# Building the gate matrix of an expert layer: 48 units ahead instead of 56, products over pairs of groups, low parts and every fourth group's plain rows on GpSimd

## The chip, the cores and the metric

The kernel runs on one core of a Trainium2 chip. The metric is the device time of one execution in microseconds, the median of three runs. Engine names are those of the profile: PE (matmuls), PEld (its weight loads), DVE (VectorE), ACT (ScalarE), POOL (GpSimd), SP (SyncE, which issues the DMAs).

## The reference

Two blocks of two layers each work on 256 tokens of width 1024. The change touches the feed-forward part of the second block's two layers, a product-key mixture of 128 x 128 = 16384 experts:

```python
q = (t @ w_pq).reshape(T, PEER_HEADS, 2, PEER_HALF)
s = jnp.einsum('thpk,hpnk->thpn', q, sub_keys)
top_s, top_i = lax.top_k(s, PEER_TOPK)
...
best_s, best_pos = lax.top_k(cand_s.reshape(T, PEER_HEADS, PEER_TOPK * PEER_TOPK), PEER_TOPK)
gate = jax.nn.softmax(best_s, axis=-1)
u = expert_down[experts]
act = jax.nn.gelu(jnp.einsum('td,thkd->thk', t, u), approximate=False)
wgt = (gate * act).astype(t.dtype)
vv = expert_up[experts]
return jnp.einsum('thk,thkd->td', wgt, vv)
```

Eight heads choose 16 experts each for every token, and the token's output is the sum of their up rows, weighted by gate times activation. All arithmetic is float32.

## The kernel before

No expert is gathered. `peer` computes the activation of all 16384 experts for all tokens, multiplies by a dense matrix of gates (zero where an expert was not chosen), and contracts with all up rows. The work runs in **units** of 128 experts (one value of the first key), 512 KB of weights each. Units 0 to 15 are the query weights `w_pq`, units 16 to 143 (ND = 144) the down rows, units 144 to 271 the up rows. Expert block x is unit 16 + x.

A unit passes through a ring of three buffers (RING). SP loads it into `raw`; ACT rounds it to fp32r (`head`, into `hi`); DVE or POOL subtracts (`rest`, into `lo`: the **low part**); PE multiplies with three products per tile (`down`, 24 matmuls of 128x256). SP may load unit i once the low part of unit i - 3 is there; ACT may start `head(i)` once PE is through with unit i - 3. ACT takes each down result out of PSUM with a Gelu (`take`): for blocks below FIRST = 56 into rows 0 to 55 of `A` [128, 128 blocks, 256 tokens], for the next STAGED = 11 blocks into a side buffer `B`, for the rest into a pair of buffers that DVE multiplies into `A` one unit at a time (`weigh`).

While PE does the query units and the first 56 down units, DVE selects the experts (`choose`, `key_numbers`). The softmax's Exp stands in ACT's order before `take(68)`, four units before the end of those ahead (PQ + FIRST - 4), so DVE waits for it there. PE transposes the picks, and DVE copies them out as i1T, i2T (the two key numbers) and gT (the gate), one column per token and pick.

Then comes the **building stretch**: 64 groups of 4 tokens (GROUP, GROUPS). For each token two 128x128 matrices are made, `hot1` (the row of first-key matches times the gate) and `hot2` (the **plain rows**: second-key matches, 0 or 1), and PE multiplies them into a 128x128 slice of the gate matrix (`gates`, 4 float32 matmuls, which the profile shows as 8 records). Three sets of buffers (HOTS) hold hot1 and hot2, so group g may be built once PE is through with group g - 3. Per group:

- DVE (`gated`): three hot1 rows with one TENSOR_SCALAR each, and all four hot2 rows with one TENSOR_TENSOR of 128x512, whose two inputs are both in SBUF (iota and i2T, broadcast);
- ACT (`gated_last`): the fourth hot1 row, in two activations;
- DVE (`into_a(g - 2)`): multiplies the PSUM gates of group g - 2 into rows 0 to 55 of `A`;
- ACT (`to_a`): after that copies the gates of blocks 56 to 127 to `A`, where no activation is yet; then the PSUM bank is free for group g + 4.

Every sixth group or so PE also does one of the 11 staged down units (`staged_after`), with ACT's `take` and `head` a group later and the low part on DVE (`rest`) four groups later. POOL makes low parts only up to BY_POOL = 75, those of the units ahead; it has nothing in the building stretch. After it one DVE instruction multiplies `B` into the 11 staged rows of `A` (`staged_mult`), and 61 down units follow with the rest on DVE, then the 128 up units (`up`).

All engines run an order written out by hand, one block per engine, with semaphores (`hot1_ready`, `hot2_ready`, `hot1_act`, `w_mm`, `w_read_dve`, `w_read_act`, `psd_read`, `lo_pool`, `lo_dve`). Lines in the functions below: DVE 2173 (hot1), 2176 (hot2), 2184 (`into_a`), 2190 (low part), 2254 (`staged_mult`); ACT 1999 (`head`), 2015 (`take` into B), 2034 and 2036 (`gated_last`), 2041 (`to_a`), 2062 (Exp); POOL 1891 (low part); PE 1910 (`down`), 1931 (`gates`).

Of the kernel before, what the change touches and what calls it, by code (L numbers as in the profile page):

```python
# [20 lines left out]
ALU = mybir.AluOpType  # L21
# [1709 lines left out]
PQ = 16  # L1731
ND = PQ + NE
NU = ND + NE
FIRST = 56
STAGED = 11
GROUP = 4
GROUPS = T // GROUP
HOTS = 3
RING = 3
BY_POOL = PQ + FIRST + RING  # L1740


def staged_after(g):

    n = (g + 1) * STAGED // GROUPS
    return PQ + FIRST + n - 1 if n > g * STAGED // GROUPS else None


ADA_UNIT = PQ + FIRST + STAGED + 8
# [12 lines left out]
def peer(nc, env, l, inp):  # L1762
# [9 lines left out]
    h_hi, h_lo = env["h_hi"], env["h_lo"]  # L1772
    pb = arena(nc, env["X_at"], tag)
    B_at = pb.at[0]
    B = pb("e_b", [P, STAGED, T])
    i1T, i2T, gT = (pb("e_" + n, [P, T]) for n in ("i1T", "i2T", "gT"))
    ngT = pb("e_ngT", [P, GROUPS])
    iota = pb("e_iota", [P, P])
# [44 lines left out]
    with ExitStack() as cx:  # L1823
        ps = cx.enter_context(nc.psum_tensor("e_ps" + str(l), [P, 8, CH], F32))
        names = """in_const in_keys diag_ready hv_ready h_lo_ready norm_mm lo_pool lo_dve unit_done psd_read score_mm sc_copied
            dve_step t_sub t_exp iv_ready picks_mm picks_copied hot1_ready hot2_ready hot1_act dist_ready neg_ready w_mm w_read_dve w_read_act
            staged_mult weighted g_hi_ready g_lo_ready gate_mm gate_ready prod_done x_done out_x in_crow in_ada ada_done""".split()
        S = {n: cx.enter_context(nc.semaphore("e_" + n + str(l))) for n in names}
        raw_in = [Q["raw0"], Q["raw1"], Q["raw2"]]
        psD = lambda n: ps[:, n % 4, 0:T]  # L1830
        psS = lambda i: ps[:, 4 + i % 2, :]
        psW = lambda g: ps[:, 4 + g % 4, :].rearrange("p (k n) -> p n k", k=GROUP)
        psY = lambda t, c: ps[:, 4 + 2 * t + c, :]

        def lo_wait(engine, i):
# [8 lines left out]
        with nc.Block() as block:  # L1844

            @block.sync
            def _(sp):
                n1 = COFF["iota"][0]

                def load(i):  # L1850
                    if i < ND:
                        src = inp["down"][l * ND + i, :, :]
                    else:
                        src = inp["up"][l * NE + (i - ND), :, :]
                    lo_wait(sp, i - RING)
                    sp.dma_start(raw[:, i % RING, :], src).then_inc(raw_in[i % RING], 16)

                sp.dma_start(keys[:, :, :].rearrange("p g t -> p (g t)"), inp["keys"][l, :, :]).then_inc(S["in_keys"], 16)
                sp.dma_start(iota[:, :], inp["consts"][:, n1:n1 + P]).then_inc(S["in_const"], 16)
                for i in range(RING, NU):  # L1860
                    if i == ADA_UNIT:
                        sp.wait_ge(S["staged_mult"], 1)
# [24 lines left out]
            def _(pool):  # L1887
                norm_late(nc, pool, env)
                for i in range(RING, BY_POOL):
                    pool.wait_ge(Q["hi_ready"], i + 1)  # L1890
                    nc.gpsimd.tensor_tensor(lo[:, i % RING, :], raw[:, i % RING, :], hi[:, i % RING, :].bitcast(F32),  # L1891
                                            ALU.subtract).then_inc(S["lo_pool"], 1)
                if more:
                    norm_early(nc, pool, env)

            @block.tensor
            def _(pe):
# [25 lines left out]
                def gates(g):  # L1923

                    pe.wait_ge(S["hot1_ready"], g + 1)
                    pe.wait_ge(S["hot2_ready"], g + 1)
                    pe.wait_ge(S["hot1_act"], g + 1)
                    if g >= 4:
                        pe.wait_ge(S["w_read_act"], g - 3)
                    for k in range(GROUP):  # L1930
                        last = nc.tensor.matmul(ps[:, 4 + g % 4, k * NE:(k + 1) * NE], hot2[:, g % HOTS, k, :], hot1[:, g % HOTS, k, :],  # L1931
                                                start=True, stop=True)
                    last.then_inc(S["w_mm"], 1)
# [53 lines left out]
                pe.wait_ge(S["w_read_act"], GROUPS)  # L1987
                for x in range(NE):
                    up(x)

# [1 line left out]
            def _(act):  # L1992
# [8 lines left out]
                def take(n):  # L2001
# [8 lines left out]
                    elif x < FIRST:  # L2010
                        ins = nc.scalar.activation(A[:, x, :], psD(n), ACT.Gelu)
                    elif x < FIRST + STAGED:
                        if x == FIRST:
                            act.wait_ge(G["x_out"], 16 * (l + 2))
                        ins = nc.scalar.activation(B[:, x - FIRST, :], psD(n), ACT.Gelu)  # L2015
                    else:
                        w = x - FIRST - STAGED
                        if w >= 2:
                            act.wait_ge(S["weighted"], w - 1)
                        ins = nc.scalar.activation(gact[:, w % 2, :], psD(n), ACT.Gelu)  # L2020
# [17 lines left out]
                def to_a(g):  # L2038

                    act.wait_ge(S["w_read_dve"], g + 1)  # L2040
                    nc.scalar.activation(A[:, FIRST:NE, g * GROUP:(g + 1) * GROUP], psW(g)[:, FIRST:NE, :], ACT.Copy).then_inc(S["w_read_act"], 1)

                def weighted_head(x):

                    if x >= 2:
                        act.wait_ge(S["unit_done"], ND + x - 1)
                    if x < FIRST:
                        act.wait_ge(S["w_read_dve"], GROUPS)
                    elif x < FIRST + STAGED:
                        act.wait_ge(S["staged_mult"], 1)  # L2050
# [21 lines left out]
                for g in range(GROUPS):  # L2072
                    if g + 2 < GROUPS:
                        gated_last(g + 2)
                    to_a(g)
# [35 lines left out]
            def _(dve):  # L2111
# [55 lines left out]
                def gated(g):  # L2167
# [3 lines left out]
                    for k in range(GROUP - 1):  # L2171
                        t = g * GROUP + k
                        ins = V.tensor_scalar(hot1[:, g % HOTS, k, :], iota[:, :], i1T[:, t:t + 1], gT[:, t:t + 1], ALU.is_equal, ALU.mult)  # L2173
                    ins.then_inc(S["hot1_ready"], 1)
                    tokens = slice(g * GROUP, (g + 1) * GROUP)
                    V.tensor_tensor(hot2[:, g % HOTS, :, :], iota[:, :].rearrange("p (a n) -> p a n", a=1).to_broadcast([P, GROUP, NE]),  # L2176
                                    i2T[:, tokens].rearrange("p (a n) -> p a n", n=1).to_broadcast([P, GROUP, NE]),
                                    ALU.is_equal).then_inc(S["hot2_ready"], 1)

                def into_a(g):  # L2180

                    dve.wait_ge(S["w_mm"], g + 1)
                    a = A[:, 0:FIRST, g * GROUP:(g + 1) * GROUP]
                    V.tensor_tensor(a, psW(g)[:, 0:FIRST, :], a, ALU.mult).then_inc(S["w_read_dve"], 1)  # L2184

                def rest(i):

# [48 lines left out]
                dve.wait_ge(S["psd_read"], PQ + FIRST)  # L2236
                for g in range(GROUPS):
                    gated(g)
                    if g >= 2:
                        into_a(g - 2)  # L2240
                    n = staged_after(g - 4) if g >= 4 else None
                    if n is not None:
                        rest(n + RING)
                into_a(GROUPS - 2)
                into_a(GROUPS - 1)
                for g in range(GROUPS - 4, GROUPS):
                    n = staged_after(g)
                    if n is not None:
                        rest(n + RING)
                dve.wait_ge(S["w_read_act"], GROUPS)  # L2250
                first = PQ + FIRST + STAGED
                dve.wait_ge(S["psd_read"], first)
                a = A[:, FIRST:FIRST + STAGED, :]
                V.tensor_tensor(a, a, B[:, :, :], ALU.mult).then_inc(S["staged_mult"], 1)
                for n in range(first, ND):
                    weigh(n)
                    rest(n + RING)
# [168 lines left out]
```

## Time and profile before

| | us |
|---|---|
| median of 3 runs | 3223.4 (3216.5 to 3225.3) |
| the profiled execution | 3224.6 |
| its span, first to last instruction | 3222.8 |
| PE busy | 2980.3 (92%) |
| DVE busy | 2309.7 (72%) |
| ACT busy | 1482.4 (46%) |
| POOL busy | 427.2 (13%) |
| building stretch, layer 0 | 1530.4 to 1655.1 |
| building stretch, layer 1 | 2558.0 to 2682.7 |

The two building stretches show in the page's second part as the slices where DMA falls to a quarter of its usual rate while DVE stays at nine tenths: the weights that are loaded there are those of 11 units only. Recorded durations of DVE and POOL overlap a little from one instruction to the next, so that the time one takes in a row of them is read from start to start.

### The profile page before, as it was taken

Reading aid. Unit: us, or ns where it says so; the run is one execution under the profiler, and the core shown is the slowest. Engines: PE = TensorE matmul, PEld = TensorE weight load, DVE = VectorE, ACT = ScalarE, POOL = GpSimd, SP = SyncE. Lnnn points to the kernel's source line nnn. Section 1 sums busy time; section 2 is a strip of 40 time slices with the busy share of each in tenths; the row PEclk is TensorE's granted clock in tenths of the full one; section 3 lists DMA queues with packets and bytes.
Section 4 is the critical chain, followed back from the end, with each engine's and each line's share of the span. In section 5 each row is a group of like instructions: output and inputs, shape, how many; then the busy total and the mean of one; then the engine's idle time right before and its main releaser. Section 6 shows DMA issues by size and latency. Waiting matters only on the chain. (4 is left out here: it accounts for less than half of the span.)

```text
span 3222.8 us, 48883 instructions
## 1 busy us (share of the span) xinstructions
PE 2980.3 (92%) x19366; PEld 2723.4 (85%) x19366; DVE 2309.7 (72%) x4103; ACT 1482.4 (46%) x2298; POOL 427.2 (13%) x250
## 2 busy tenths in 40 slices
PE   6899989989998997999889999998699989999998
PEld 6688889878887886899789988887599879998887
DVE  5868996686899664794976677677489496556665
ACT  3344433434443343445654455553354565445454
POOL 0100000010000000598000000001079600000000
PEclk9899999999999997999999999999699999999999
DMA  6335554543555451455137677773145414556664
GB/s 207 144 125 187 200 189 160 191 162 125 182 197 195 159 190 57 151 179 185 45 125 237 221 244 250 265 268 129 50 162 184 150 47 139 184 180 192 195 193 161
DMA packets 125974, 547.95 MB, mean 170 GB/s; under 512 B 13715, under 2 KB 17972, under 8 KB 101300
## 3 DMA queue, kind: packets, MB, share of 16 engines
q1 hardware_dynamic: 124428, 542.21, 49.2%
q10 hardware_dynamic: 1320, 2.62, 0.5%
q8 instruction: 155, 2.54, 0.3%
q14 instruction: 71, 0.58, 0.1%
HBM read 538.48 MB, written 6.29 MB: 169 GB/s over the span
## 5 line engine op out<-in xcount | busy, mean ns | idle before, releaser
L1910 PE MATMUL e_ps<-k_hhi,q_hi 128*128 128x256 f32 x2304 | 658.6, 286 | 0.1
L1910 PE MATMUL e_ps<-k_hlo,q_hi 128*128 128x256 f32 x2304 | 653.9, 284 | 0.0
L1910 PE MATMUL e_ps<-k_hhi,q_lo 128*128 128x256 f32 x2304 | 653.5, 284 | 0.0
L2190 DVE TENSOR_TENSOR q_lo<-q_raw,q_hi 128x1024 fp32r<-128x1024 f32 x394 | 482.5, 1225 | 185.5 <-ACT q_hi L1999 184.5
L1999 ACT ACTIVATE q_hi<-q_raw 128x1024 fp32r<-128x1024 f32 x538 | 564.0, 1048 | 6.3 <-DMA q_raw<-down 3.1
L738 DVE TENSOR_TENSOR k_wlo<-k_raw,k_whi 128x2048 fp32r<-128x2048 f32 x158 | 360.4, 2286 | 146.6 <-ACT k_whi L565 146.5
L1910 PEld LDWEIGHTS e_ps<-k_hhi,q_hi 128*128 128x128 f32 x2304 | 445.1, 193 | 0.5 <-DVE k_hlo L2217 0.5
L1910 PEld LDWEIGHTS e_ps<-k_hlo,q_hi 128*128 128x128 f32 x2304 | 444.8, 193 | 0.0
L1910 PEld LDWEIGHTS e_ps<-k_hhi,q_lo 128*128 128x128 f32 x2304 | 444.1, 193 | 0.0
L565 ACT ACTIVATE k_whi<-k_raw 128x2048 fp32r<-128x2048 f32 x158 | 300.7, 1910 | 251.8 <-DMA k_raw<-ws 95.6
L1891 POOL TENSOR_TENSOR q_lo<-q_raw,q_hi 128x1024 fp32r<-128x1024 f32 x144 | 370.0, 2580 | 80.3 <-ACT q_hi L1999 79.9
L1944 PE MATMUL e_ps<-q_hi,e_ghi 128*128 128x512 f32 x1024 | 315.5, 389 | 2.9 <-DVE e_glo L2209 2.9
L1944 PE MATMUL e_ps<-q_lo,e_ghi 128*128 128x512 f32 x1024 | 315.4, 389 | 0.0
L1944 PE MATMUL e_ps<-q_hi,e_glo 128*128 128x512 f32 x1024 | 315.1, 389 | 0.0
L423 PE MATMUL f_psA<-k_hhi,k_whi 128*128 128x256 f32 x1024 | 297.6, 291 | 14.2 <-DVE k_wlo L738 14.2
L423 PE MATMUL f_psA<-k_hlo,k_whi 128*128 128x256 f32 x1024 | 292.6, 286 | 0.0
L423 PE MATMUL f_psA<-k_hhi,k_wlo 128*128 128x256 f32 x1024 | 292.5, 286 | 0.0
L2053 ACT ACTIVATE e_ghi<-e_a 128x256 fp32r<-128x256 f32 x256 | 106.9, 418 | 339.5 <-PE e_ps L1944 339.5
L1944 PEld LDWEIGHTS e_ps<-q_hi,e_ghi 128*128 128x128 f32 x1024 | 192.0, 188 | 43.1 <-issue 3.6
L1944 PEld LDWEIGHTS e_ps<-q_lo,e_ghi 128*128 128x128 f32 x1024 | 192.2, 188 | 40.1
L1944 PEld LDWEIGHTS e_ps<-q_hi,e_glo 128*128 128x128 f32 x1024 | 192.2, 188 | 39.9
L423 PEld LDWEIGHTS f_psA<-k_hhi,k_whi 128*128 128x128 f32 x1024 | 199.7, 195 | 16.8 <-issue 16.5
(349 smaller groups left out, 5454.7 us busy)
## 6 DMA issues: line engine op xcount, KB each, us to landing
k_raw<-ws SPq DMA_DIRECT2D x180, 1024.0 KB, 4.8
q_raw<-down SPq DMA_DIRECT2D x288, 512.0 KB, 3.5
q_raw<-up SPq DMA_DIRECT2D x256, 512.0 KB, 4.2
k_x<-ada SPq DMA_DIRECT2D x48, 512.0 KB, 3.7
e_ada<-ada SPq DMA_DIRECT2D x48, 512.0 KB, 4.9
out<-k_x SPq DMA_DIRECT2D x3, 1024.0 KB, 4.2
k_x<-out SPq DMA_DIRECT2D x3, 1024.0 KB, 6.8
k_x<-x SPq DMA_DIRECT2D x2, 1024.0 KB, 6.6
```

The costliest lines, as they stand in the source:

```text
L423: last = nc.tensor.matmul(psA[:, n % 4, f * T:(f + 1) * T], w[:, c:c + P], x[:, kt, :], start=kt == 0 and i == 0, stop=kt == KT - 1 and i ...
L565: nc.scalar.activation(w_hi[:, g % NW, :], raw[:, g % NRAW, :], ACT.Copy).then_inc(G["hi_ready"], 1)
L738: V.tensor_tensor(w_lo[:, g % NRAW, :], raw[:, g % NRAW, :], w_hi[:, g % NW, :].bitcast(F32), ALU.subtract).then_inc(G["lo_ready"], 1)
L1891: nc.gpsimd.tensor_tensor(lo[:, i % RING, :], raw[:, i % RING, :], hi[:, i % RING, :].bitcast(F32), ALU.subtract).then_inc(S["lo_pool"], 1)
L1910: last = nc.tensor.matmul(psD(n), w, h, start=kt == 0 and i == 0, stop=kt == KT - 1 and i == 2)
L1944: last = nc.tensor.matmul(psY(t, c), g[:, b, tok], w[:, r, c * CH:(c + 1) * CH], start=x == 0 and i == 0, stop=x == NE - 1 and i == 2)
L1999: nc.scalar.activation(hi[:, i % RING, :], raw[:, i % RING, :], ACT.Copy).then_inc(Q["hi_ready"], 1)
L2053: nc.scalar.activation(g_hi[:, x % 2, :], A[:, x, :], ACT.Copy).then_inc(S["g_hi_ready"], 1)
L2190: V.tensor_tensor(lo[:, i % RING, :], raw[:, i % RING, :], hi[:, i % RING, :].bitcast(F32), ALU.subtract).then_inc(S["lo_dve"], 1)
```

## The change

FIRST goes from 56 to 48 and STAGED from 11 to 19: eight more down units of each layer are done inside the building stretch and eight fewer ahead of it, so the same 83 units are through when it ends. The products of gates and activations (`into_a`) and the copies (`to_a`) go by pairs of groups, 32 instead of 64, with the rows of staged units that are already taken counted in (`rows_in_a`, 48 rising to 65): a staged unit's Gelu is split at token CUT, the earlier tokens going to `B`, the later ones straight to `A`. `staged_mult` becomes 19 instructions of 24 to 256 elements, 2776 together, instead of one of 2816. The low parts that the building stretch makes go from DVE (11) to POOL (19), and POOL also makes the hot2 rows of every group with g % 4 == 3, with four TENSOR_SCALARs of 128x128, each of one SBUF tensor input and a column of scalars.

```diff
-FIRST = 56
-STAGED = 11
+FIRST = 48
+STAGED = 19
...
+PAIRS = GROUPS // 2
...
-BY_POOL = PQ + FIRST + RING
+BY_POOL = PQ + FIRST + STAGED + RING
...
+STAGED_IN = [g for g in range(GROUPS) if staged_after(g) is not None]
+CUT_PAIR = [min(PAIRS, (g + 4) // 2) for g in STAGED_IN]
+CUT = [2 * GROUP * p for p in CUT_PAIR]
+CUT_AT = [sum(CUT[:k]) for k in range(STAGED + 1)]
+def rows_in_a(p):
+    return FIRST + sum(c <= p for c in CUT_PAIR)
...
-        psW = lambda g: ps[:, 4 + g % 4, :].rearrange("p (k n) -> p n k", k=GROUP)
+        psW = lambda p: ps[:, 4 + 2 * (p % 2):6 + 2 * (p % 2), :].rearrange("p b (k n) -> p n (b k)", k=GROUP)
...
-                for i in range(RING, BY_POOL):
+                for i in range(RING, PQ + FIRST + RING):
+                    rest(i)
+                pool.wait_ge(S["in_const"], 16)
+                pool.wait_ge(S["picks_copied"], 3)
+                for g in range(GROUPS):
+                    if g % 4 == 3:
+                        pool.wait_ge(S["w_mm"], g - HOTS + 1)
+                        for k in range(GROUP):
+                            t = g * GROUP + k
+                            ins = nc.gpsimd.tensor_scalar(hot2[:, g % HOTS, k, :], iota[:, :], i2T[:, t:t + 1], None, ALU.is_equal)
+                        ins.then_inc(S["hot2_pool"], 1)
+                    n = staged_after(g - 3) if g >= 3 else None
+                    if n is not None:
+                        rest(n + RING)
...
-                    pe.wait_ge(S["hot2_ready"], g + 1)
+                    if g % 4 == 3:
+                        pe.wait_ge(S["hot2_pool"], g // 4 + 1)
+                    else:
+                        pe.wait_ge(S["hot2_ready"], 3 * (g // 4) + g % 4 + 1)
                     pe.wait_ge(S["hot1_act"], g + 1)
                     if g >= 4:
-                        pe.wait_ge(S["w_read_act"], g - 3)
+                        pe.wait_ge(S["w_read_act"], (g - 4) // 2 + 1)
...
-                        ins = nc.scalar.activation(B[:, x - FIRST, :], psD(n), ACT.Gelu)
+                        k = x - FIRST
+                        ins = nc.scalar.activation(B[:, CUT_AT[k]:CUT_AT[k + 1]], psD(n)[:, 0:CUT[k]], ACT.Gelu)
+                        if CUT[k] < T:
+                            ins.then_inc(S["b_part"], 1)
+                            ins = nc.scalar.activation(A[:, x, CUT[k]:T], psD(n)[:, CUT[k]:T], ACT.Gelu)
...
+                def to_a(p):
+                    act.wait_ge(S["w_read_dve"], p + 1)
+                    n = rows_in_a(p)
+                    nc.scalar.activation(A[:, n:NE, p * 2 * GROUP:(p + 1) * 2 * GROUP], psW(p)[:, n:NE, :], ACT.Copy).then_inc(S["w_read_act"], 1)
...
+                    if g % 4 == 3:
+                        return
...
+                def into_a(p):
+                    dve.wait_ge(S["w_mm"], 2 * p + 2)
+                    n = rows_in_a(p)
+                    dve.wait_ge(S["psd_read"], PQ + n)
+                    a = A[:, 0:n, p * 2 * GROUP:(p + 1) * 2 * GROUP]
+                    V.tensor_tensor(a, psW(p)[:, 0:n, :], a, ALU.mult).then_inc(S["w_read_dve"], 1)
...
                     gated(g)
-                    if g >= 2:
-                        into_a(g - 2)
-                    n = staged_after(g - 4) if g >= 4 else None
-                    if n is not None:
-                        rest(n + RING)
+                    if g >= 3 and g % 2:
+                        into_a((g - 3) // 2)
...
-                a = A[:, FIRST:FIRST + STAGED, :]
-                V.tensor_tensor(a, a, B[:, :, :], ALU.mult).then_inc(S["staged_mult"], 1)
+                for k in range(STAGED):
+                    a = A[:, FIRST + k, 0:CUT[k]]
+                    V.tensor_tensor(a, a, B[:, CUT_AT[k]:CUT_AT[k + 1]], ALU.mult).then_inc(S["staged_mult"], 1)
```

DVE's order in the middle of the building stretch of layer 0, before (e_hot_12769 is hot1, e_hot_12770 hot2, e_a `A`, q_lo the low part):

```order
L2173 TENSOR_SCALAR e_hot_12769<-e_iota_12768,e_i1T_12764,e_gT_12766 128x128 x3
L2176 TENSOR_TENSOR e_hot_12770<-e_iota_12768,e_i2T_12765 128x512
L2184 TENSOR_TENSOR e_a_12771<-e_ps,e_a_12771 128x56x4
L2190 TENSOR_TENSOR q_lo<-q_raw,q_hi 128x1024
L2173 TENSOR_SCALAR e_hot_12769<-e_iota_12768,e_i1T_12764,e_gT_12766 128x128 x3
L2176 TENSOR_TENSOR e_hot_12770<-e_iota_12768,e_i2T_12765 128x512
```

And after the change, where groups 29, 30 and 31 are built:

```order
L2216 TENSOR_SCALAR e_hot_12769<-e_iota_12768,e_i1T_12764,e_gT_12766 128x128 x3
L2221 TENSOR_TENSOR e_hot_12770<-e_iota_12768,e_i2T_12765 128x512
L2231 TENSOR_TENSOR e_a_12771<-e_ps,e_a_12771 128x55x8
L2216 TENSOR_SCALAR e_hot_12769<-e_iota_12768,e_i1T_12764,e_gT_12766 128x128 x3
L2221 TENSOR_TENSOR e_hot_12770<-e_iota_12768,e_i2T_12765 128x512
L2216 TENSOR_SCALAR e_hot_12769<-e_iota_12768,e_i1T_12764,e_gT_12766 128x128 x3
L2231 TENSOR_TENSOR e_a_12771<-e_ps,e_a_12771 128x55x8
```

The product into `A` stands once in two groups and is twice as wide, one hot2 in four is gone, and no low part is left between them.

POOL's order from the end of the units ahead of layer 0, before (what follows the low parts is the next layer's norm):

```order
L1891 TENSOR_TENSOR q_lo<-q_raw,q_hi 128x1024 x72
L1080 TENSOR_SCALAR k_xss<-k_xss 128x2
```

and after:

```order
L1906 TENSOR_TENSOR q_lo<-q_raw,q_hi 128x1024 x64
L1918 TENSOR_SCALAR e_hot_12770<-e_iota_12768,e_i2T_12765 128x128 x4
L1906 TENSOR_TENSOR q_lo<-q_raw,q_hi 128x1024
L1918 TENSOR_SCALAR e_hot_12770<-e_iota_12768,e_i2T_12765 128x128 x4
L1906 TENSOR_TENSOR q_lo<-q_raw,q_hi 128x1024
L1918 TENSOR_SCALAR e_hot_12770<-e_iota_12768,e_i2T_12765 128x128 x4
```

POOL, which stood still in this stretch, now has 16 times four plain rows with 19 low parts between them, so a plain row can stand behind a low part and the other way round.

## Rows read from the trace of the kernel before

**Rows 1.** The page, part 1: busy us (share of the span) xinstructions.
```profile
PE 2980.3 (92%) x19366; PEld 2723.4 (85%) x19366; DVE 2309.7 (72%) x4103; ACT 1482.4 (46%) x2298; POOL 427.2 (13%) x250
```
**Rows 2.** Stretches: length, then each engine busy (count), PE clock, DMA share, GB/s.
```profile
1320.00:1525.00 205.00, 205.00 (x1715) 205.00 (x1714) 153.93 (x460) 100.90 (x149) 176.24 (x70) 1.00 0.54 176
1530.00:1655.00 125.00, 101.51 (x753) 96.25 (x754) 118.56 (x326) 84.58 (x205) 0.00 (x0) 0.93 0.15 47
...
2558.00:2683.00 125.00, 101.79 (x755) 97.11 (x756) 118.45 (x326) 84.58 (x205) 0.00 (x0) 0.93 0.15 47
```
**Rows 3.** The waits in 1526 to 1656 us: us in total, times, longest.
```profile
ACT e_a L2041 <- DVE e_a L2184: 39.4, 53, 3.8
...
DVE e_a L2184 <- PE e_ps L1931: 5.9, 5, 1.6
```
**Rows 4.** The timeline of DVE in the building stretch: start, us, engine, line.
```profile
1543.40 0.85 DVE L2173 TENSOR_SCALAR e_hot<-e_iota,e_i1T,e_gT 128x128 f32<-128x128 f32 x3
1544.16 0.68 DVE L2176 TENSOR_TENSOR e_hot<-e_iota,e_i2T 128x512 f32<-128x512 f32 x1
1544.77 0.38 DVE L2184 TENSOR_TENSOR e_a<-e_ps,e_a 128x224 f32<-128x224 f32 x1
1545.18 1.23 DVE L2190 TENSOR_TENSOR q_lo<-q_raw,q_hi 128x1024 fp32r<-128x1024 f32 x1
1546.32 0.85 DVE L2173 TENSOR_SCALAR e_hot<-e_iota,e_i1T,e_gT 128x128 f32<-128x128 f32 x3
```
**Rows 5.** The timeline of PE: matmuls of a down unit, then three groups' gate matmuls.
```profile
1439.81 0.28 PE L1910 MATMUL e_ps<-k_hhi,q_hi 128*128 128x256 f32 x1
1439.93 0.28 PE L1910 MATMUL e_ps<-k_hlo,q_hi 128*128 128x256 f32 x1
...
1542.00 2.84 PE L1931 MATMUL e_ps<-e_hot,e_hot 128*128 128x128 f32 x24
```
**Rows 6.** The timeline of DVE and POOL in the selection.
```profile
1391.32 0.19 DVE L2157 CAST e_tf<-e_ti 128x64 f32<-128x64 uint32 x1
1391.44 2.39 DVE L2159 CAST e_bf<-e_bx 128x64 f32<-128x64 uint32 x1
1393.87 1.22 DVE L2162 TENSOR_TENSOR e_hots<-e_bf,e_iota 128x1024 f32<-128x1024 f32 x1
1395.12 3.31 DVE L2164 TENSOR_TENSOR e_hots<-e_hots,e_tf 128x1024 f32<-128x1024 f32 x1
...
1391.38 2.40 POOL L1891 TENSOR_TENSOR q_lo<-q_raw,q_hi 128x1024 fp32r<-128x1024 f32 x1 [0.47 <-ACT q_hi L1999]
```
**Rows 7.** The timeline of DVE and POOL where the first rows are built.
```profile
1526.67 2.49 DVE L2173 TENSOR_SCALAR e_hot<-e_iota,e_i1T,e_gT 128x128 f32<-128x128 f32 x1
...
1526.73 2.35 POOL L1891 TENSOR_TENSOR q_lo<-q_raw,q_hi 128x1024 fp32r<-128x1024 f32 x1
```
**Rows 8.** Groups of instructions, whole span: a DVE search with one input.
```profile
L2129 DVE MAX8 e_tv<-e_sc 128x8 f32<-128x128 f32 x64 | 13.7, 276 | 0.0
```
**Rows 9.** Groups of instructions of POOL, whole span: busy us, mean ns.
```profile
L700 POOL TENSOR_SCALAR f_stat<-f_stat 128x8 f32<-128x8 f32 x8 | 1.6, 199 | 153.9 <-DVE f_stat L848 153.6
...
L708 POOL MEMSET f_ones<- 128x128 f32 x2 | 0.4, 205 | 0.0
```
**Rows 10.** The timeline of ACT in the building stretch.
```profile
1543.82 0.38 ACT L2015 ACTIVATE e_b<-e_ps 128x256 f32<-128x256 f32 x1
1544.09 1.06 ACT L1999 ACTIVATE q_hi<-q_raw 128x1024 fp32r<-128x1024 f32 x1
1545.03 0.40 ACT L2034 ACTIVATE e_hot<-e_iota,e_i1T 128x128 f32<-128x128 f32 x1
...
1545.87 0.39 ACT L2041 ACTIVATE e_a<-e_ps 128x288 f32<-128x288 f32 x1
1546.16 0.39 ACT L2034 ACTIVATE e_hot<-e_iota,e_i1T 128x128 f32<-128x128 f32 x1
```
**Rows 11.** The timeline of DVE where the exponentials come back.
```profile
1516.90 0.42 DVE L2228 TENSOR_REDUCE e_esum<-e_iv 128x16 f32<-128x256 f32 x1 [37.84 <-ACT e_iv L2062]
```

More of the change, by code:

```diff
@@ L1774, in peer @@
     B_at = pb.at[0]
-    B = pb("e_b", [P, STAGED, T])
+    assert CUT_AT[STAGED] * 4 <= 11264
+    B = pb("e_b", [P, 11264 // 4])
     i1T, i2T, gT = (pb("e_" + n, [P, T]) for n in ("i1T", "i2T", "gT"))
@@ L1825, in peer @@
         names = """in_const in_keys diag_ready hv_ready h_lo_ready norm_mm lo_pool lo_dve unit_done psd_read score_mm sc_copied
-            dve_step t_sub t_exp iv_ready picks_mm picks_copied hot1_ready hot2_ready hot1_act dist_ready neg_ready w_mm w_read_dve w_read_act
-            staged_mult weighted g_hi_ready g_lo_ready gate_mm gate_ready prod_done x_done out_x in_crow in_ada ada_done""".split()
+            dve_step t_sub t_exp iv_ready picks_mm picks_copied hot1_ready hot2_ready hot2_pool hot1_act dist_ready neg_ready w_mm w_read_dve w_read_act
+            staged_mult b_part weighted g_hi_ready g_lo_ready gate_mm gate_ready prod_done x_done out_x in_crow in_ada ada_done""".split()
         S = {n: cx.enter_context(nc.semaphore("e_" + n + str(l))) for n in names}
@@ L1861, in _ @@
                     if i == ADA_UNIT:
-                        sp.wait_ge(S["staged_mult"], 1)
+                        sp.wait_ge(S["staged_mult"], STAGED)
                         if more:
@@ L1888, in _, with rest @@
                 norm_late(nc, pool, env)
-                for i in range(RING, BY_POOL):
+                def rest(i):
                     pool.wait_ge(Q["hi_ready"], i + 1)
@@ L1892, in _ @@
                                             ALU.subtract).then_inc(S["lo_pool"], 1)
+                for i in range(RING, PQ + FIRST + RING):
[12 more added lines that the diff above has]
+                        rest(n + RING)
+                for g in range(GROUPS - 3, GROUPS):
+                    n = staged_after(g)
+                    if n is not None:
+                        rest(n + RING)
                 if more:
@@ L1986, in _ @@
                 last.then_inc(S["gate_mm"], 1)
-                pe.wait_ge(S["w_read_act"], GROUPS)
+                pe.wait_ge(S["w_read_act"], PAIRS)
                 for x in range(NE):
@@ L2036, in gated_last @@
                     nc.scalar.activation(row, row, ACT.Relu, bias=gT[:, t:t + 1], scale=ngT[:, g:g + 1]).then_inc(S["hot1_act"], 1)
-                def to_a(g):
-                    act.wait_ge(S["w_read_dve"], g + 1)
-                    nc.scalar.activation(A[:, FIRST:NE, g * GROUP:(g + 1) * GROUP], psW(g)[:, FIRST:NE, :], ACT.Copy).then_inc(S["w_read_act"], 1)
+                def to_a(p):
+                    act.wait_ge(S["w_read_dve"], p + 1)
+                    n = rows_in_a(p)
+                    nc.scalar.activation(A[:, n:NE, p * 2 * GROUP:(p + 1) * 2 * GROUP], psW(p)[:, n:NE, :], ACT.Copy).then_inc(S["w_read_act"], 1)
                 def weighted_head(x):
@@ L2047, in weighted_head @@
                     if x < FIRST:
-                        act.wait_ge(S["w_read_dve"], GROUPS)
+                        act.wait_ge(S["w_read_dve"], PAIRS)
                     elif x < FIRST + STAGED:
-                        act.wait_ge(S["staged_mult"], 1)
+                        act.wait_ge(S["staged_mult"], x - FIRST + 1)
                     else:
@@ L2074, in _ @@
                         gated_last(g + 2)
-                    to_a(g)
+                    if g % 2:
+                        to_a(g // 2)
                     n = staged_after(g - 1) if g else None
@@ L2178, in gated @@
                                     ALU.is_equal).then_inc(S["hot2_ready"], 1)
[L2180 to L2184, printed above, removed]
+                def into_a(p):
[4 more added lines that the diff above has]
+                    V.tensor_tensor(a, psW(p)[:, 0:n, :], a, ALU.mult).then_inc(S["w_read_dve"], 1)
                 def rest(i):
@@ L2238, in _ @@
                     gated(g)
-                    if g >= 2:
-                        into_a(g - 2)
-                    n = staged_after(g - 4) if g >= 4 else None
-                    if n is not None:
-                        rest(n + RING)
[L2244 to L2250, printed above, removed]
+                    if g >= 3 and g % 2:
+                        into_a((g - 3) // 2)
+                into_a(PAIRS - 1)
                 first = PQ + FIRST + STAGED
+                dve.wait_ge(S["w_read_act"], PAIRS)
                 dve.wait_ge(S["psd_read"], first)
-                a = A[:, FIRST:FIRST + STAGED, :]
-                V.tensor_tensor(a, a, B[:, :, :], ALU.mult).then_inc(S["staged_mult"], 1)
+                for k in range(STAGED):
+                    a = A[:, FIRST + k, 0:CUT[k]]
+                    V.tensor_tensor(a, a, B[:, CUT_AT[k]:CUT_AT[k + 1]], ALU.mult).then_inc(S["staged_mult"], 1)
                 for n in range(first, ND):
```

## The prediction

> **What bounds the kernel now.** I read the page first, then the stretches, the waits of the building stretch, and its timeline engine by engine. PE is busy 92% of the span [rows 1]. In the stretch ahead of the building it is busy 205 of 205 us, beside a POOL that is busy 176 of them [rows 2]; what is moved out of such a stretch saves PE's full time. In the building stretch, 1530.4 to 1655.1 us (124.7 us; 2558.0 to 2682.7 in the other layer), PE is busy 101.5 of 125 and DVE 118.6, and POOL not at all [rows 2]. ACT waits 39.4 us for DVE's products, DVE waits 5.9 us for PE [rows 3]. So DVE sets the length there. Its timeline says the same: from start to start the three hot1 rows take 0.76, the hot2 instruction 0.61, a low part 1.14, and the product 0.30 (recorded 0.38, less the 0.08 by which neighbours overlap) [rows 4]. 64 x 1.67 + 10 x 1.14 = 118.3, and 5.9 of waits give 124.2 of the 124.7.
>
> **What the change does to it, in each of the two layers.**
>
> *Eight units less ahead.* A down unit is 24 matmuls, 0.12 us from start to start [rows 5]: 2.88 us. The units ahead go from 72 to 64 (queries included): -23.0 us, all of it on the path, since PE is never idle there. The cover to look at is the Exp: DVE has waited 37.8 us for it when it comes [rows 11], and it comes 23.0 us earlier with the units. 14.8 us of the wait are left, so the end of the selection is not on the path and this costs nothing.
>
> *The building stretch for DVE.* 64 x 0.76 = 48.6 for hot1; 48 x 0.61 = 29.3 for the hot2 that remain; 32 products of 449 elements on average (128 partitions, 48 to 65 blocks of 8 tokens). Between the 224-element product (0.30) and the 512-element instruction (0.61) lie 1.08 ns an element, so 0.54 each, 17.4. No low part. Sum 95.3, against 118.3.
>
> *The same for the others.* PE: 64 groups at 0.95 (three in 2.84 [rows 5]) and 19 units: 60.6 + 54.7 = 115.3, and at the mean granted clock of 0.93 that this stretch has [rows 2] 124. ACT: 0.84 a group for its hot1 row, at most 0.58 for a pair's copy (twice 0.29), 0.54 for a Gelu in two parts and 0.94 for a head [rows 10]: 53.8 + 18.6 + 28.1 = 100.5 at most. POOL: 19 low parts of 2.4 [rows 6] and 64 rows. None reaches the 147.7 us that have to be beaten (124.7 + 23.0). If nothing else happened, PE would set the end.
>
> *What happens besides: POOL and DVE keep each other out.* This is the term that decides. A cast of 64 elements takes 0.19 alone and 2.39 beside a low part on POOL that began 0.06 us before it; a product of two SBUF tensors takes 1.22 and 3.31 [rows 6]; and the very first hot1 row of the stretch, which meets POOL's last low part, takes 2.49, ending 0.08 us after POOL does [rows 7]. An unhindered one takes 0.34 (0.85 for three that start 0.255 apart [rows 4]). So one low part costs a DVE instruction of these kinds 2.20, 2.09 or 2.15 us; I take 2.15. The search with one input has its 276 ns on average [rows 8] beside a POOL that is busy 86% of the time, so DVE's product out of PSUM, with one SBUF input, should pass. Hot1 and hot2 are 77.9 of DVE's 95.3 us, and they stand in one unbroken row: nearly every low part will hit one. 18 of the 19 fall inside the stretch: 18 x 2.15 = 38.7, less 0.6 for those that begin during a product: 38.1.
>
> The Trainium skill (SBUF — State Buffer, Who interferes with whom) says that DVE in a mode with two ports, or with two SBUF inputs, and GpSimd take one shared pair of ports, and that whoever comes first has it for the whole instruction. By the whole 2.40 us the term would be 4.5 us larger and the layer 1.8 us slower than before; the rows say 2.15, and the sum goes by them.
>
> *POOL's plain rows.* The trace has none of this kind. From below: a POOL TENSOR_SCALAR of 8 elements is recorded with 199 ns and a MEMSET of 128 with 205 [rows 9], so 0.20. From above: 128 elements at the rate of a low part (2.2 us over 1024 beyond those 0.2) make 0.47. It has one tensor input, like the lower rows, and I take 0.30. Of a low part DVE feels 0.2 less than is recorded; and in DVE's own gaps of some 0.07 part of it vanishes. I take 0.13 felt per row, with ends of 0.03 and 0.27: 64 x 0.13 = 8.3 (2 to 17).
>
> The Trainium skill (GPSIMD Engine Reference, 3.1 Elementwise) gives 1.8 cycles of 1.2 GHz per element as the best of a loop with more than two steps; as an estimate that is 0.19 for 128 elements and with the 0.20 of the row above 0.39. By it the term would be about 14 and the layer 3 us slower than before; no row here shows it.
>
> *Waits for PE.* DVE waits 5.9 us now [rows 3], where PE takes a unit at the slower clock. DVE will be the later one more often, but PE has 19 units to fit in; I take 3.3 (0 to 8). Where POOL has just begun a low part when a fourth group is due, PE waits some 2 us more for that group's plain rows; three sets of buffers carry DVE on meanwhile, and it lies in the same bounds.
>
> *Behind the stretch.* Nineteen products of 24 to 256 elements replace one of 2816: with the same elements 18 times a start of 0.07, 1.3 us more. DVE's next low part is needed three units (8.6 us) later, so PE hides it. POOL's last low part, for unit 85, starts when the head after unit 82 is done, some 1.4 us after that unit, and takes 2.4: it is ready 1.9 us before PE is through with units 83 and 84. With that cover gone it would cost up to 2 us once.
>
> *The sum.* Building stretch 95.3 + 38.1 + 8.3 + 3.3 = 145.0 against 147.7: **-2.7 us a layer, -5.4 in all**. Against the profiled execution (3224.6) that is 3219.2; it lies 1.2 over the median of the runs (3223.4), so for the median I say **3218**. Eight units and 23 us of DVE's work are moved, and nearly all of it is eaten by the ports.
>
> **The rivals.**
>
> *A. The blocking costs little; PE becomes the bound.* If POOL's instructions mostly met DVE where it waits or multiplies out of PSUM, the stretch would be PE's 124 and 5.9 of waits: 130, -17.7 a layer, 3188. Halfway it is 3205. For it: where PE sets the end, DVE stands still for part of the time, and a low part that starts then costs nothing. Against: rows 6 and 7, where each meeting costs nearly the whole POOL instruction, and a DVE row of work with no gap in it [rows 4]. The case spans 3180 to 3203.
>
> *B. Slower: POOL's plain rows are long.* The place is the four rows of every fourth group, which stand between DVE's hot1 rows; each takes the ports once, and behind them PE waits for the group. The point from which it decides: 0.13 + 2.7 / 64 = 0.17 us felt per row brings the layer to no change, 0.13 + (2.7 + 4.85) / 64 = 0.25 to 0.3% slower. At 0.6 us a row (felt 0.42) the term is 27 and not 8.3: +16 a layer, **3255**; at 0.45, 3236. For it: POOL takes more than twice DVE's time on the low parts (2.4 to 1.14). Against: the 199 and 205 ns of rows 9. A worse count of PE waits ends in the same place. The case spans 3233 to 3270.
>
> *C. The eight units are not hidden at all*, because the end of the selection comes later than thought. Then DVE would have to lose over 14.8 us ahead of the stretch, and nothing there changes but that fewer units go by. With none of the 23.0 us saved it would be 3264.
>
> **How the numbers follow.** My case has 0.63; it spans 3203 to 3232 by the ends of its terms (the rows 2 to 17, the waits 0 to 8, two layers). Rival A has 0.15, B 0.20, C 0.02. A measurement of this kernel tells about 0.3% (9.7 us) from no change: 3213.7 to 3233.1. Of my case 0.16 lie under that, 0.44 within, 0.03 over. Faster: 0.16 + 0.15 = 0.31. Same: 0.44. Slower: 0.03 + 0.20 + 0.02 = 0.25. The range goes from within A to the middle of B, 3192 to 3248; outside it lie about 0.08 on either side.
>
> **What would show it right or wrong.** In the profile after: the building stretch some 145 us long, with PE busy about 80% of it; DVE's hot1 and hot2 recorded at 2.2 to 2.6 us wherever POOL does a low part, and at their 0.34 and 0.68 elsewhere; about 38 us of DVE's busy time above its own 95; the plain rows on POOL at 0.3 to 0.35 us; the Exp's wait at 15 us; the stretches ahead and behind PE-bound as now. The low part of the rows wrong: a stretch under 135 (A), or plain rows recorded above 0.5 us and PE waiting for POOL (B). If DVE's hot1 rows stay at 0.34 throughout, the mechanism on which the sum rests is not there.

## The result, and the profile after

| | before | after |
|---|---|---|
| median of 8 runs, us | 3220.7 (3212.4 to 3225.7) | 3232.5 (3230.2 to 3241.0) |
| ratio to before | | 1.0041 (95%: 1.0029 to 1.0052) |
| span of the profiled execution | 3222.8 | 3230.4 |

The change makes the kernel 0.4% slower. The forecast was 3218, 5 us less than before; the measured time moved the other way, by 12 us, and lies inside the stated range. The building stretch of layer 0, after: first the matmuls that write the gate matrix (count, min/median/max ns, first and last start), then the stretch as a whole, in the columns of [rows 2]:

```profile
L1968 PE MATMUL e_ps<-e_hot,e_hot x512: 272/275/553, 1506.8 to 1656.0; 128*128 128x128 f32 x171
...
1506.00:1656.00 150.00, 123.54 (x945) 120.94 (x945) 120.78 (x269) 89.83 (x206) 90.70 (x81) 0.91 0.19 64
```

Beside [rows 2]: measured from the first to the last gate matmul, the stretch is 149.5 us instead of 124.7; it begins 23.6 us earlier and ends 1.1 us later than before, PE is still busy only 82% of it, at a mean clock of 0.91 instead of 0.93, and DVE, which was busy 95% of it, is busy 81%. Neither sets the length by its own work alone. The waits from 1500 to 1680 us say who waits:

```profile
DVE e_a L2231 <- PE e_ps L1968: 23.6, 12, 3.7
...
PE e_ps L1968 <- issue: 15.3, 11, 2.8
...
DVE e_hot L2216 <- PE e_ps L1968: 5.8, 4, 2.8
```

DVE waits 29.4 us for PE where it waited 5.9 [rows 3]: 23.6 of them at the product into `A`, 5.8 at a hot1 row. And PE waits too. What PE waits for stands mostly under "issue", where the view names no releaser. The timeline shows it. Two rows of POOL, and PE with its gate matmuls (start, length, idle before):

```profile
1613.57 2.38 POOL L1906 TENSOR_TENSOR q_lo<-q_raw,q_hi 128x1024 fp32r<-128x1024 f32 x1 [1.28 <-ACT q_hi L2036]
1615.93 2.86 POOL L1918 TENSOR_SCALAR e_hot<-e_iota,e_i2T 128x128 f32<-128x128 f32 x4
...
1618.89 2.05 PE L1968 MATMUL e_ps<-e_hot,e_hot 128*128 128x128 f32 x8 [4.17 <-POOL e_hot L1918]
```

A low part starts on POOL at 1613.57; the four plain rows of the group that PE wants next stand behind it and end at 1618.79; PE starts 0.10 us later, after 4.17 us of nothing. So it goes in most of the 16 such groups of layer 0: in 11 of them PE's gate matmuls start 0.10 us after the last row's recorded end, behind gaps of 0.3 to 4.2 us, 19.3 together. Before 13 of the 16 a low part ends right where the rows begin, and 18.8 of the 19.3 stand in such groups.

The groups of instructions in the stretch (busy us, mean ns, idle before):

```profile
L2216 DVE TENSOR_SCALAR e_hot<-e_iota,e_i1T,e_gT 128x128 f32<-128x128 f32 x190 | 79.4, 473 | 5.8 <-PE e_ps L1968 5.8
...
L1918 POOL TENSOR_SCALAR e_hot<-e_iota,e_i2T 128x128 f32<-128x128 f32 x64 | 47.6, 759 | 6.3 <-PE e_ps L1968 6.3
```

Against 0.34 unhindered, the hot1 rows are recorded 25.7 us longer in all; this is what I call blocking. Hot2 has none (682 ns on average for 0.68 us). Fourteen rows beside a low part, 1.6 us late on average, make 22.7 of it; one more low part costs 0.2, and the other 2.8 are delays of some 0.1 beside POOL's plain rows. And a plain row, which I had at 0.30, has these times (min/median/max ns):

```profile
L1918 POOL TENSOR_SCALAR e_hot<-e_iota,e_i2T x64: 596/602/1197, 1508.7 to 1654.4; 128x128 f32<-128x128 f32 x64
```

Last, what stands behind the stretch. The Exp's wait is as forecast:

```profile
1493.30 0.42 DVE L2275 TENSOR_REDUCE e_esum<-e_iv 128x16 f32<-128x256 f32 x1 [14.77 <-ACT e_iv L2104]
```

POOL's last low part is not. POOL, DVE and PE, 1656 to 1669 us:

```profile
1660.56 7.05 POOL L1906 TENSOR_TENSOR q_lo<-q_raw,q_hi 128x1024 fp32r<-128x1024 f32 x1 [1.35 <-ACT q_hi L2036]
...
1659.64 4.29 DVE L2294 TENSOR_TENSOR e_a<-e_a,e_b 128x24 f32<-128x24 f32 x19 [2.67 <-ACT e_b L2053]
...
1664.18 1.22 DVE L2237 TENSOR_TENSOR q_lo<-q_raw,q_hi 128x1024 fp32r<-128x1024 f32 x1
1665.32 2.57 DVE L2252 TENSOR_TENSOR e_a<-e_a,e_gact 128x256 f32<-128x256 f32 x1
...
1667.67 0.58 PE L1944 MATMUL e_ps<-k_hhi,q_hi 128*128 128x256 f32 x1 [2.80 <-POOL q_lo L1906]
```

The low part takes 7.05 us, not 2.4. DVE's nineteen products and the instructions behind them all have two inputs in SBUF and follow each other without a gap. Seven of the products had started when POOL's record begins; the other twelve and two more instructions went ahead of the low part, until it got its turn at about 1665.3 (1665.3 + 2.3 = 1667.6) and the next product took 2.57 us instead of 0.42. PE waits 2.8 us and then does most of the next unit at the slower pace, 0.21 us from matmul to matmul instead of 0.12. From the end of the gate matmuls to the end of the down units it is 183.0 us a layer, 179.5 before.

### The profile page after: what moved, and what is told of

The parts are those of the page before. It is cut to its first block and busy times, and to the rows that moved or that the text cites. A ratio compares the mean times of both kernels' runs of the same rounds, so it can differ in the third digit from the quotient of the medians.

```text
span 3230.4 us, 48987 instructions
## 1 busy us (share of the span) xinstructions
PE 2978.9 (92%) x19366; PEld 2727.5 (84%) x19366; DVE 2318.9 (72%) x4021; ACT 1472.4 (46%) x2268; POOL 589.5 (18%) x400
## 5 line engine op out<-in xcount | busy, mean ns | idle before, releaser
L2237 DVE TENSOR_TENSOR q_lo<-q_raw,q_hi 128x1024 fp32r<-128x1024 f32 x372 | 455.8, 1225 | 173.1 <-ACT q_hi L2036 172.7
L1906 POOL TENSOR_TENSOR q_lo<-q_raw,q_hi 128x1024 fp32r<-128x1024 f32 x166 | 437.7, 2647 | 184.3 <-ACT q_hi L2036 183.8
L423 PE MATMUL f_psA<-k_hhi,k_whi 128*128 128x256 f32 x1024 | 298.4, 291 | 14.2 <-DVE k_wlo L738 14.2
```

The costliest lines, as they stand in the source:

```text
L423: last = nc.tensor.matmul(psA[:, n % 4, f * T:(f + 1) * T], w[:, c:c + P], x[:, kt, :], start=kt == 0 and i == 0, stop=kt == KT - 1 and i ...
L2237: V.tensor_tensor(lo[:, i % RING, :], raw[:, i % RING, :], hi[:, i % RING, :].bitcast(F32), ALU.subtract).then_inc(S["lo_dve"], 1)
```

## The experiments

All lengths are of one layer: "ahead" from the first down matmul to the first gate matmul, "stretch" to the end of the last gate matmul, "behind" to the end of the down units. "Blocked" is what hot1 and hot2 rows are recorded above 0.34 and 0.68; "idle" is the time of the stretch in which DVE does nothing, for whatever it waits. The figures are means of the two layers of the profiled execution; where the layers differ by over 1 us both stand.

| | ahead | stretch | behind | DVE blocked | DVE idle | median us | ratio to before (95%) |
|---|---|---|---|---|---|---|---|
| before | 220.1 | 124.7 | 179.5 | 0.2 | 6.5 | | |
| the change | 196.9 | 149.5 | 183.0 | 25.7 | 29.5 | 3232.5 | 1.0041 (1.0029 to 1.0052) |
| last low part on DVE | 197.1 | 151.8, 145.2 | 178.6 | 26.8 | 30.6, 23.8 | 3223.7 | 1.0011 (1.0002 to 1.0020) |
| rows on DVE | 197.0 | 143.6 | 178.9 | 31.1 | 9.1 | 3220.6 | 1.0004 (0.9995 to 1.0013) |
| low parts on DVE | 197.2 | 128.5 | 178.6 | 2.2 | 11.4 | 3184.0 | 0.9888 (0.9874 to 0.9902) |
| both on DVE | 197.1 | 130.9, 132.0 | 178.6 | 0.4 | 8.3 | 3191.4 | 0.9906 (0.9891 to 0.9921) |
| low parts behind the rows | 197.2 | 134.1 | 183.1 | 32.1 | 8.9, 7.6 | 3204.4 | 0.9951 (0.9934 to 0.9967) |
| that, and last low part on DVE | 197.1 | 134.8 | 178.6 | 32.3 | 8.7 | 3194.6 | 0.9927 (0.9904 to 0.9949) |
| pairs alone (56 and 11) | 220.4 | 129.4 | 178.7 | 0.4 | 13.1 | 3229.9 | 1.0035 (1.0021 to 1.0050) |
| before, low parts on POOL | 220.0 | 133.2, 136.6 | 178.8 | 20.5 | 6.8, 10.3 | 3243.4 | 1.0070 (1.0047 to 1.0094) |
| rows of every second group on POOL, low parts on DVE | 197.2 | 125.5, 128.1 | 178.6 | 5.0 | 14.2, 17.1 | 3181.0 | 0.9877 (0.9860 to 0.9893) |

My theory when I began: POOL's plain rows come late, behind low parts, and PE and DVE wait for them. The rival: the products over pairs of groups cause the waits.

**The last low part on DVE.**

```diff
-BY_POOL = PQ + FIRST + STAGED + RING
+BY_POOL = PQ + FIRST + STAGED + RING - 1
...
                 dve.wait_ge(S["psd_read"], first)
+                rest(first - 1 + RING)
                 for k in range(STAGED):
```

(and POOL's closing loop one group shorter)

> The change with one thing different: the last low part of the units inside (unit 85) is made by DVE, ahead of the 19 products of the side buffer, and not by POOL. Theory (ports: DVE's 19 products stand back to back and keep POOL's last low part from starting, 7.05 us instead of 2.4, so that PE waits 2.8 us and then runs half a spell at the lower clock): the stretch of building stays at 149.5 us, the down units behind it go from 183.0 to 179.6 us, 3.5 us a layer, 7 us in all: about 3225.5, or 1.002 of before. Rival (PE waits there because the units themselves come late, whoever makes the low part): the stretch behind stays at 183, 3232.

Behind the stretch 178.6 instead of 183.0, 4.4 us a layer, and 9 us in the medians. PE's wait came from the late low part and not from the units. The stretch itself is 151.8 in one layer and 145.2 in the other, though nothing in it was edited: differences of a few us in the stretch alone say little.

**The plain rows back on DVE.**

```diff
-                    if g % 4 == 3:
-                        pe.wait_ge(S["hot2_pool"], g // 4 + 1)
-                    else:
-                        pe.wait_ge(S["hot2_ready"], 3 * (g // 4) + g % 4 + 1)
+                    pe.wait_ge(S["hot2_ready"], g + 1)
...
-                    if g % 4 == 3:
-                        return
```

(and POOL's four rows taken out)

> The change with the plain rows of every fourth group back on DVE; the low parts stay on POOL. Theory (rows of 0.58 us on POOL come late behind low parts and PE, then DVE, wait for them): DVE gets 16 x 0.61 = 9.8 us more work a layer, its waits for PE fall from 29 to some 10, and the rows' share of the blocking (a few us) goes: the stretch of building 141 to 146 instead of 149.5, some 3217 to 3225 in all. Rival (the waits come from the products and copies over pairs of groups): waits stay near 29, the stretch becomes about 156, 3245.

The stretch is 143.6 and DVE is idle for 9.1 us, though it has 9.8 us more to do. The pairs are not what made it 29.5.

This run also has something to say on the late low part. POOL makes the last one here too, and it becomes ready in the middle of the same row of nineteen products (POOL, then DVE):

```profile
1655.11 2.57 POOL L1906 TENSOR_TENSOR q_lo<-q_raw,q_hi 128x1024 fp32r<-128x1024 f32 x1 [0.61 <-ACT q_hi L2027]
...
1655.15 2.67 DVE L2283 TENSOR_TENSOR e_a<-e_a,e_b 128x104 f32<-128x104 f32 x2
```

It gets its turn 0.2 us later, ahead of one of the products, and behind the stretch it is 178.9. In the change it had to let fourteen instructions of the same kind pass. Both layers of both runs show the same; what decides who goes next is not shown.

**The low parts back on DVE.**

```diff
-BY_POOL = PQ + FIRST + STAGED + RING
+BY_POOL = PQ + FIRST + RING
...
                     if g >= 3 and g % 2:
                         into_a((g - 3) // 2)
+                    n = staged_after(g - 4) if g >= 4 else None
+                    if n is not None:
+                        rest(n + RING)
```

(the four left over after `into_a(PAIRS - 1)`, and none on POOL)

> The change with the 19 low parts inside back on DVE (18 of them in the stretch, 1.14 each = 20.5 us); the plain rows stay on POOL. Theory (a low part on POOL blocks DVE's rows and delays POOL's own plain rows): blocking falls from 25.5 us to under 6, waits from 29 to 10 or 15, the wait behind the stretch (3.5) goes: stretch 134 to 142, some 3195 to 3212 in all. Rival (pairs cause the waits): stretch near 150, 3225 to 3232.

128.5, below the 134 that were expected at least, and 3184.0. With no low part in its queue POOL waits for PE and not PE for POOL:

```profile
L2209 DVE TENSOR_SCALAR e_hot<-e_iota,e_i1T,e_gT 128x128 f32<-128x128 f32 x190 | 56.1, 348 | 3.1 <-PE e_ps L1961 3.0
...
L1918 POOL TENSOR_SCALAR e_hot<-e_iota,e_i2T 128x128 f32<-128x128 f32 x64 | 53.8, 856 | 74.6 <-PE e_ps L1961 74.6
```

The rows are even longer here (856 ns on average; beside DVE's hot2 or a low part on DVE they are recorded with up to 1.75 us, alone with 0.60), and PE starts on their end in none of the 16 groups of this layer and in one of the other, after 0.8 us. DVE's hot1 are hardly touched by them (348 ns, 2.2 us in all; none is late by more than some 0.1): the rows are slow, but they do not keep DVE out for long.

**Both on DVE.** The last two edits together.

> Both back on DVE; what stays is 48 units ahead, 19 inside, and the products over pairs. DVE's work is then 64 x 1.37 + 17.4 + 18 x 1.14 = 125.6 us a layer. Theory (POOL's part of the change is what costs): waits 6 to 10, stretch 132 to 136, 12 to 15 us a layer under before: 3193 to 3200. Rival (pairs cause the waits, some 29): stretch 155, about 3235.

131.4 on average and 3191.4, both a little better than the 132 and 3193 that were expected at least. So against this version the rows on POOL alone gain 2.9 us a layer (the intervals of the two ratios overlap, so this gain is read from the stretches alone), the low parts on POOL alone cost 12.1, and the two together cost 18.0: 8.8 us more than their sum. The two loads on POOL hurt each other.

**The order on POOL alone.** If they cost because they meet, the order is enough:

```diff
                         ins.then_inc(S["hot2_pool"], 1)
-                    n = staged_after(g - 3) if g >= 3 else None
-                    if n is not None:
-                        rest(n + RING)
+                        for k in range(max(0, g - 6), g - 2):
+                            n = staged_after(k)
+                            if n is not None:
+                                rest(n + RING)
```

> The change with POOL's order alone different: a low part that is due goes behind the plain rows of the next fourth group, never ahead of them (up to three groups later). Nothing else moves. Theory (the two loads on POOL hurt together, since the four rows of 0.58 us wait behind a low part of 2.4 us; alone they cost +12.1 and -2.9 us a layer against neither, together +18): DVE's waits for PE fall from 29.5 to 10 or 15 us, its blocking stays near 25, the stretch of building goes from 149.6 to 138 to 144; with what stays behind the stretch 3215 to 3222 in all. Rival (the rows are late whatever stands ahead of them, because DVE's blocking by low parts shifts the whole loop): stretch 147 to 151, 3230.

The same instructions on the same engines in another order: 134.1 instead of 149.5, 15.3 us a layer, below the expected 138, and 3204.4. DVE's idle time falls by 21 us to 8.2, while its blocking, which was expected to stay near 25, rises by 6 to 32.1. The window and the groups:

```profile
1504.00:1639.00 135.00, 120.14 (x948) 116.87 (x949) 126.08 (x269) 89.71 (x206) 88.08 (x81) 0.95 0.20 67
```

```profile
L2217 DVE TENSOR_SCALAR e_hot<-e_iota,e_i1T,e_gT 128x128 f32<-128x128 f32 x189 | 85.4, 505 | 1.4 <-PE e_ps L1969 1.4
...
L1918 POOL TENSOR_SCALAR e_hot<-e_iota,e_i2T 128x128 f32<-128x128 f32 x64 | 46.6, 743 | 41.1 <-PE e_ps L1969 41.1
```

POOL does as much as before the edit (88.1 us to 90.7), but now it is POOL that waits for PE, 41.1 us instead of 6.3. PE starts on the end of the plain rows in one of the 16 groups of layer 0 instead of 11. DVE is busy 93% of the stretch: it sets the length again. The order gives back more than the 8.8 us above. The plain rows take 9.8 us of work from DVE; in this order that is worth 9.4 us (143.6 to 134.1), and only 2.9 with the low parts on DVE (131.4 to 128.5), where PE is busy for 115.5 of 128.5 us; that PE's lack of room is the reason is argued, not shown.

**Both repairs.**

> The change with both repairs: a low part never ahead of plain rows on POOL, and the last low part (unit 85) on DVE ahead of the 19 products. Theory (two separate costs, which add): the order alone gave 15.4 us a layer in the stretch of building (149.6 to 134.2) and the last low part 4.4 us behind it; with both the stretch is 133 to 136, what is behind it 178.5, some 3195 in all (3190 to 3200). Rival (the wait for the last low part was only a matter of where the stretch ended in the clock's spells, and moves elsewhere): 3203 or more.

134.8 and 178.6, 3194.6. The two costs add, as expected.

**The pairs alone.** The version with both on DVE, with FIRST = 56 and STAGED = 11.

> 56 units ahead and 11 inside as before, everything on DVE as before; only the products and copies over pairs of groups and the split Gelu are new. Theory: DVE's work is 64 x 1.37 + 32 x 0.54 + 10 x 1.14 = 116.4 us against 118.3; the stretch of building is 119 to 123 us instead of 124.7, some 2 to 4 us a layer less, 3212 to 3218 in all. So of the 15 us a layer by which the run with both on DVE beats before, most is the eight units that PE does in its free time. Rival (the pairs are what gains, since they free ACT and the banks earlier): 8 us a layer or more, under 3204.

Theory and rival both miss: 129.4 instead of 124.7, and slower than before by 0.35%. DVE's work is 2 us less as computed, but it is idle for 13.1 us instead of 6.5, and PE's mean clock in the stretch is lower:

```profile
1532.00:1662.00 130.00, 106.25 (x755) 101.60 (x756) 116.89 (x295) 79.86 (x183) 0.00 (x0) 0.88 0.14 45
```

0.88 to 0.93 in [rows 2]. The PSUM banks are handed back for two groups at once, so that PE's work comes in larger lumps; that this is the reason is argued, not shown. What the run does show is the worth of the eight units: from here to both on DVE it is 23.2 us less ahead and 2.0 us more in the stretch, 21 us a layer, of which the pairs take some 4 away.

**What a low part on POOL costs DVE, by itself.** The kernel before, one constant:

```diff
-BY_POOL = PQ + FIRST + RING
+BY_POOL = PQ + FIRST + STAGED - 1 + RING
```

> The kernel before with one constant changed: POOL makes the 10 low parts that fall into the stretch of building (the last one, unit 85, stays on DVE). DVE is the bound there and hardly waits, so this measures what a low part on POOL costs DVE. DVE is rid of 10 x 1.14 = 11.4 us a layer. If each blocks DVE for 2.15 us as the prediction had it: +21.5, the stretch becomes 134.8 and the whole 3240. If for the 1.8 us that a blocked row showed in the run with the plain rows back on DVE, and 17 of 18 hit: +17, the stretch 130 to 131, the whole 3231. Rival (a DVE that is never late loses nothing, the low part runs in its waits): stretch near 114 to 118, 3203.

The first case comes true: 133.2 and 136.6 for 134.8, and 3243.4 for 3240. In each layer all ten low parts block a hot1 row, by 2.03 to 2.05 us each. Its timeline, DVE and POOL:

```profile
1544.07 2.88 DVE L2173 TENSOR_SCALAR e_hot<-e_iota,e_i1T,e_gT 128x128 f32<-128x128 f32 x3
```

```profile
1544.23 2.39 POOL L1891 TENSOR_TENSOR q_lo<-q_raw,q_hi 128x1024 fp32r<-128x1024 f32 x1 [16.14 <-ACT q_hi L1999]
```

Three rows take 2.88 us beside the low part and 0.85 elsewhere, as in [rows 4]. On DVE the low part would have taken 1.14. Moving it to an idle POOL costs DVE 0.9 us each, and ten a layer take it from 118.2 us busy to 126.3.

**Rows of every second group on POOL, low parts on DVE.** As the version with the low parts on DVE, with `g % 2 == 1` for `g % 4 == 3` on POOL, PE and DVE.

> Low parts on DVE, plain rows of every second group on POOL instead of every fourth. DVE's work falls by 16 x 0.61 = 9.8 us a layer. Theory (with every fourth group PE is nearly the bound: 115.3 us of work at full clock in a stretch of 128.6): little is left to gain, stretch 122 to 128, 3172 to 3184 in all. Rival (POOL's four rows of 0.58 us and up, twice as often, make PE wait again): stretch 130 to 140, 3188 to 3208.

3181.0, ratio 0.9877 (0.9860 to 0.9893), the fastest of all, but not apart from the 0.9888 of every fourth group. The stretch is 125.5 us in one layer and 128.1 in the other, for 122 to 128; in the first PE is busy for 113.7 us and DVE for 111.2. Little is left, as expected.

## Why the prediction missed, point by point

- *Eight units less ahead, -23.0.* Right: -23.2, and the Exp's wait left 14.77 where 14.8 was forecast.
- *DVE's own work, 95.3.* Right: 120.0 busy in the stretch less 25.7 blocked is 94.3; the first rows lie ahead of it.
- *Waits for PE, 3.3 (0 to 8).* **This is the step that failed: 29.5.** I had seen the place ("where POOL has just begun a low part when a fourth group is due, PE waits some 2 us more") and then said that three sets of buffers carry DVE on. They do not. DVE works in order, and after the rows of two more groups stands the product into `A` that needs the late group: 23.6 of the 29.4 us are waits at a product, ten of the twelve at one whose pair ends with a fourth group, and only 5.8 are at a hot1 row, where a buffer has to come free. The low parts stood ahead of the rows in 13 of 16 groups. The order on POOL alone takes 21 us of DVE's idle time and 15.3 us of the stretch away.
- *Blocking by low parts, 38.1.* Unit price nearly right, count and mean wrong. The run with ten low parts in the old kernel gives 2.04 each (2.15 forecast). In the change 17 low parts began in the stretch, not 18. Three of them found DVE waiting for PE and cost 0.2 us together. Fourteen blocked a hot1 row, two by 2.0 or 2.1 and twelve by only 1.4 to 1.7, since DVE's product out of PSUM ran beside the low part first. The prediction took off 0.6 us for that in all; it was some half a us in twelve cases. One of them, POOL and then DVE:

```profile
1576.91 2.36 POOL L1906 TENSOR_TENSOR q_lo<-q_raw,q_hi 128x1024 fp32r<-128x1024 f32 x1 [3.94 <-ACT q_hi L2036]
...
1576.91 0.61 DVE L2231 TENSOR_TENSOR e_a<-e_ps,e_a 128x440 f32<-128x440 f32 x1
1577.43 2.52 DVE L2216 TENSOR_SCALAR e_hot<-e_iota,e_i1T,e_gT 128x128 f32<-128x128 f32 x3
```

- *Plain rows, felt 0.13 each, 8.3.* Both halves wrong in opposite ways. They take 0.60 recorded, above my upper end of 0.47, but DVE feels some 0.04 of each: 2.8. The step that priced a row by what DVE feels of it and never by its length is at fault: its length matters to PE. The Trainium skill (GPSIMD Engine Reference, 3.1 Elementwise) makes it 0.39 as an estimate, its best rate for 128 elements on top of the 0.20 of [rows 9]; the measured 0.60 decides.
- *Behind the stretch, 0, cover 1.9 us.* Wrong: +3.5. I let POOL's low part start when it was ready; it had to wait 4.7 us for a row of DVE instructions. The Trainium skill (SBUF — State Buffer, Who interferes with whom) says that the one that is first has the shared pair of ports for its whole instruction. For a single meeting the trace agrees: the hot1 rows beside a low part end 0.08 us after it. Which of the two comes next in a row of DVE instructions differed from run to run, fourteen instructions later here and one later with the rows on DVE.
- *The sum.* Stretch 149.5 for 145.0: 94.3 + 25.7 + 29.5 for 95.3 + 46.4 + 3.3. Two large errors of opposite sign, waits +26 and blocking -21, and +3.5 behind. Per layer -23.2 + 24.7 + 3.5 = +5.0, 10 in all; the medians say 11.8. That the stretch came within 5 us of the forecast, and the time within the range, is luck. The case's own span was also too narrow: the ends of its terms taken together (rows 2 to 17, waits 0 to 8, two layers) give 3199 to 3245, not 3203 to 3232.
- *The signs.* PE busy 82% of the stretch and the Exp's wait came as said. DVE's hot1 reached 2.45 us, but 25.7 us of blocking stand for 38, the plain rows are at 0.60 for 0.30 to 0.35, and PE waited 2.8 us behind the stretch. Rows above 0.5 us and PE waiting for POOL had been named as signs of rival B.
- *The rivals.* B came nearest: it had the place, rows of 0.6 us with PE waiting behind them, and said that a worse count of PE's waits ends there too; 3232.5 lies just under its 3233 to 3270. But its price was what DVE feels, 27 us and 3255 for 0.6 us a row, and DVE felt 2.8. A did not come: the stretch was 149.5 and not 130. C did not either: the 23 us ahead were saved.

## What to carry to other kernels

Price an instruction that is moved to an idle engine in two ways, by what it takes from the others and by when its result is there. Engines that work in order pass a late result on: here one late group in four stopped PE, and DVE at the product that needed it. On an in-order queue put the long work that has slack (a low part could go up to three groups later) behind the short work that someone waits for: here that order alone was worth 0.9%. And work that shares a port with the bound engine is not free on the idle one: 1.14 us on DVE became 2.04 us of DVE's time when POOL did it.

## What the hardware showed that I had not expected

A POOL TENSOR_SCALAR of 128 elements with a column of scalars takes 0.60 us and yet delays DVE's rows by some 0.04 on average, while a 2.39 us low part delays one by 2.04: the length of a POOL instruction and the time for which it keeps DVE out are different things. And a recorded duration on POOL can be mostly waiting: a low part of 2.35 us was recorded with 7.05 while fourteen DVE instructions with two SBUF inputs went ahead of it. It is no rule that such a row keeps POOL out, since in another run a low part got in between two of the same instructions after 0.2 us.
